# Requesting weight pieces two jobs ahead in the query and gate chunks of a two-layer decoder kernel

## The chip, the cores and the metric

The kernel runs on one core of a Trainium2 chip. The metric is the device time of one execution in microseconds (us). Five engines work side by side, each with its own instruction order: PE (TensorE, matrix products), DVE (VectorE), ACT (ScalarE), POOL (GpSimd) and SP (SyncE, which here issues every DMA). They meet through semaphores: an instruction waits until a named counter has reached a value.

## The reference, cut to what matters

A sequence of 1024 tokens of width 1024 passes two layers, each with a branch, a residual sum and a gated per-layer embedding, and a last norm. Layer 0's branch is latent attention. Layer 1, in which the change lies, is sparse attention:

```
q, k, v, qi, ki, wi, z = split(h @ w_in)       # h: the normalised residual stream, w_in: 1024 x 3144
q, k, qi, ki = rope(each)
score = sum over 8 indexer heads of wi * relu(qi . ki), causal
idx   = the 256 keys of largest score, for each query
o     = softmax attention of each query over its 256 keys (8 heads, 2 key/value heads)
y     = (o * silu(z)) @ w_out
```

Everything is float32. The set of 256 keys must be exact, so the kernel finds the 256th largest score of each query by a binary search over the 32 bits of the float.

## The kernel before, in words

**Products.** Each float32 operand is split into a high part that TensorE takes in one pass and the low remainder, and a product is three passes (lines 2050 to 2052: low by high, high by low, high by high). A projection is cut into chunks of 512 weight columns, and a chunk into 8 jobs. A query job makes 128 tokens by 512 columns, a gate job 128 columns by 512 tokens; either runs over the 8 row blocks d = 0 to 7 of the weight, so 24 matrix instructions of 512 columns.

**Weight pieces.** A chunk's weight comes in 8 pieces, one for each d, of 128 by 512 floats (256 KB). For a piece, SP loads it into one of three raw slots (line 1260 is SP's wait for the slot, that is for the split of the piece three before it; the DMA follows), POOL copies the high part (line 1398, CAST) and subtracts it from the piece for the low part (line 1401). Both parts go to a ring that holds two chunks, so that the next chunk's pieces arrive while this one computes. PE waits for piece d just before its three passes of that d, in the chunk's first job.

**The order around the change.** One Python function, `plan`, writes a list of steps, and each engine walks through the same list and emits what is its own of each step. So what SP does in a job has the order of the list: first the requests for weight pieces (`ahead`), then the job's own store: for a query job the rotated rows (line 1305, behind DVE's last rotation instruction), for a gate job the rows after ACT's SiLU (line 1296). A request that stands in job t is thus issued behind the store of job t-1.

**Where it runs.** Layer 1's input projection is taken in this order: the index columns, key and value, the first query chunk (called stage A here: it requests the pieces of the second query chunk), the second query chunk (stage B: it requests those of the first gate chunk), the first gate chunk (stage C: it requests those of the second gate chunk), the second gate chunk (stage D, which requests no input pieces). The first query chunk's own pieces are requested in the key and value jobs, by the same function.

**The search.** One bit of the 32 is searched in each of these jobs, and in some extra rounds between. For a bit, DVE counts the scores below a candidate for three of the query blocks (line 1945, three times) and prepares the next candidate (line 1949), ACT counts for the other three (line 1560, three times), then DVE does the job's own work: in a query job the rotation (lines 1681, 1682, 1685, 1686, from the PE result in PSUM), in a gate job one product with the row factors (line 1813). Then comes the end of the bit: line 1953 compares the counts (6 columns), line 1961 sets the next candidate (6 columns), and the next bit starts from it. When the 32 bits are done, DVE forms the exact threshold and the masks (lines 1966 to 2004), in stage D, between the row products of that stage, and the attention starts on PE.

**Results in PSUM.** PE's results go to a ring of four banks for these jobs; a bank is free again when DVE has taken the result out (lines 1682 and 1813), and PE waits for that before it starts the fourth job further on.

Of the kernel before, what the change touches and what calls it, by code (L numbers as in the profile page):

```python
# [31 lines left out]
KD = D // P  # L32
# [76 lines left out]
def plan():  # L109
# [35 lines left out]
    def w(chunk, d, shared=False):  # L145
        lay, i, name, src, c0, n, buf = chunk
        res = RES[buf]
        g = granules[0]
        granules[0] += 1
        first = (lay, i) == (0, 0)  # L150
        done = "w0" if first or shared and d % 2 else "w"
        ld = "first_ld%d" % FIRST_AT[g] if g in FIRST_AT else "raw_ld%d" % (g % RAW_SLOTS)
        incs = {done: 1, ld: 1}
        if first or shared:
            incs["w_hi"] = 1
        s = add("w_first" if first else "w_shared" if shared else "w", incs, src=src, d=d, c0=c0, cols=n, raw_free=raw_free(g),
                buf=buf, g=g, ld=ld, reader=read_by.get(res) if d == 0 else None)
        split_at.append((done, s.after[done]))
        w_after[(lay, i, d)] = split_at[g]
# [7 lines left out]
            return None  # L167
        return split_at[g - RAW_SLOTS if g - RAW_SLOTS >= KD else g % RAW_SLOTS]

    def ahead(chunk, job):  # L170

        for d in ([0, 1] if job == 0 else [job + 1] if job + 1 < KD else []):
            w(chunk, d)

    def small_piece(kind, res, k, **kw):
# [23 lines left out]
    def next_chunk(lay, i):  # L199
        at = [c[:2] for c in CHUNKS].index((lay, i)) + 1  # L200
        return CHUNKS[at] if at < len(CHUNKS) else None
# [16 lines left out]
    def proj(lay, i, job, freed, incs, **kw):  # L218
        c = chunk_of(lay, i)
        half = kw.pop("half", {"z": job // 4, "kpe": job, "kiwi": job}.get(c[2]))  # L220
        kw.setdefault("m", job % 4 if c[2] == "z" else 0)
        tiles = [job] if half is None else range(4 * half, 4 * half + 4)
        if "parts" not in kw:
            kw["parts"] = None
        begun = kw.get("begun")
        s = add("proj", dict(incs, a_full=1), ring=kw.pop("ring", "A"), jobs=0 if begun is not None else 1, freed=freed,
                lay=lay, chunk=i, name=c[2], cols=c[5],
                buf=c[6], job=job, half=half, w_ready=[w_after[(lay, i, d)] for d in range(KD)],
                act=max(lo_at[("act", t)] for t in tiles), **kw)
        if begun is not None:  # L230
            s.banks, s.free = [begun], [[]]
        read_by[RES[c[6]]] = ("a_full", s.after["a_full"])
        return s
# [18 lines left out]
    def z_chunk(lay, i, base, prefetch=True, extra=None):  # L252
        for job in range(8):
            st = search_begin() if lay else None
            if prefetch:
                ahead(next_chunk(lay, i), job)
            slot = job % 2
            if lay == 0:
                proj(lay, i, job, ["zr"], {"zr": 1, "zs": 1, "z_st%d" % slot: 1}, slot=slot, base=base)
            else:  # L260
                proj(lay, i, job, ["zr"], {"zr": 1, "zs": 1, "z_st%d" % slot: 1}, slot=slot, base=base, rb=rows_at[job // 4],
                     side_read=now["found"], ring="B" if base and job == 7 else "A")
                gate_free[slot] = now["z_st%d" % slot]
                search_end(st)
            if extra:
                extra(8 * (base // CW) + job)

    def rope_job(lay, i, job, slot, extra_inc=None, **kw):
        inc = {"rot_in": 1, "rot": 1}
        inc.update(extra_inc or {})  # L270
        return proj(lay, i, job, ["rot"], inc, slot=slot, **kw)
# [130 lines left out]
    def pe_load(h):  # L402
        return add("pe_load", {"pe_ld%d" % (h % 2): 1}, h=h, stored=(now["pe_st0"], now["pe_st1"]),
                   reader=now["a_full"]).after["pe_ld%d" % (h % 2)]
    pe_w = []
    z_chunk(0, 2, 0, extra=z0_extra)
    z_chunk(0, 3, CW, prefetch=False, extra=z0_extra)


# [383 lines left out]
    def search_begin():  # L793

        if bits:
            first = not now["cand"]
            st = add("bit", {"cand": 1 if first else 0, "tally": len(ACT_TILES)}, bit=bits.pop(0), first=first)
            for b in (6, 7):
                bank_free[b] = bank_free[b] + [("tally", st.after["tally"])]
            return st  # L800

    def search_end(st):

        if st:
            add("bit_end", {"cand": 1}, bit=st.n["bit"], tally=st.after["tally"])
# [4 lines left out]
    for t in range(KV_EARLY, T):  # L810
        for job in range(KV_EARLY) if t == KV_EARLY else ():
            ahead(next_chunk(1, 2), job)
        ahead(next_chunk(1, 2), t)
        st = search_begin()
        kv_job(t)
        search_end(st)
        if t == 5:
            search()
    for i in (3, 4):
        for t in range(T):  # L820
            ahead(next_chunk(1, i), t)
            slot = t % 2
            st = search_begin()
            rope_job(1, i, t, slot, extra_inc={"st%d" % slot: 1}, base=(i - 3) * CW, st_before=now["st%d" % slot])
            search_end(st)
# [48 lines left out]
    k0 = add("k0_load", {"k0_ld": 1}, stored=q_stored)  # L874
    add("silu_room", {}, rot=now["rot"])
    z_chunk(1, 5, 0, extra=z_extra)
    z_chunk(1, 6, CW, prefetch=False, extra=z_extra)
    while after_bits:
# [74 lines left out]
def build(nc, x_t, in_cols, p, positions, w_in0, q_norm, kv_norm, w_uq, w_uk, w_uv, w_out0, w_in1, w_out1,  # L953
          ple_proj, ple_gate, final_norm, freqs, out):
    steps, total = plan()
    weights = {"mla_in": w_in0, "dsa_in": w_in1, "out0": w_out0, "out1": w_out1,
               "gate0": ple_gate[0], "gate1": ple_gate[1]}
# [1374 lines left out]
```

How the kernel before makes its waits and increments, by code:

```python
        @block.sync  # L1213
# [6 lines left out]
                    sp.dma_start(frq[:], freqs.partition_broadcast(P)).then_inc(sem["const_ld"], 16)  # L1220
                    sp.dma_start(pos_i[:], positions.rearrange("b (t p) -> p (b t)", p=P),
                                 allow_slow_non_contiguous=True).then_inc(sem["const_ld"], 16)
                    sp.dma_start(t2[:, 0:RANK], q_norm.partition_broadcast(P)).then_inc(sem["lat_ld"], 16)
                    sp.dma_start(t2[:, RANK:2 * RANK], kv_norm.partition_broadcast(P)).then_inc(sem["lat_ld"], 16)
                elif k == "x_split":
                    d, half = n["d"], n["half"]
                    sp.dma_start(x_at(d, half), x_t[d * P:(d + 1) * P, half * CW:(half + 1) * CW]
                                 ).then_inc(sem["x_ld%d" % (half * KD + d)], 16)
                elif k == "pe_split":
                    sp.wait_ge(sem["lo"], s.after["lo"])
                    t = n["t"]
                    for part in range(2):
                        for u in range(2):
                            sp.dma_start(pe_dram[part * 64:(part + 1) * 64, u::2, t * P:(t + 1) * P],
                                         in4(turned_at(t)[u * 64:(u + 1) * 64, part * CW:(part + 1) * CW])
                                         ).then_inc(sem["pe_st%d" % (t % 2)], 16)
                elif k == "qi_split":
                    sp.wait_ge(sem["lo"], s.after["lo"])
                    for part in range(2):
                        for u in range(2):
```

## Time and profile before

| | before |
|---|---|
| median of 3 runs (lowest, highest) | 1292.19 us (1290.57, 1292.65) |
| the profiled execution's own time | 1293.26 us |
| its span, first to last instruction | 1291.5 us |
| PE busy | 1269.8 us, 98% |
| DVE, ACT, POOL busy | 814.7 (63%), 594.9 (46%), 509.6 us (39%) |
| granted clock of TensorE, mean | 0.998 of full |

The time of one execution is the span and 1.76 us around it. Busy shares are averages over stages that differ; a busy PE includes matrix instructions whose ends are modelled. Times in the rows are counted from the start of the span. In a timeline row the two numbers are start and duration, then engine, line, operation, what is written and read, and in brackets how long the engine had been idle and what ended that.

### The profile page before, as it was taken

To read this page: it belongs to the slowest core of one execution; us is meant where nothing else is said; L and a number is where in the kernel's file an instruction comes from. 1 tells how busy PE (TensorE), PEld (TensorE's weight loads), DVE (VectorE), ACT (ScalarE), POOL (GpSimd) and SP (SyncE) were. 2 spreads that over 40 slices of the span, in tenths; PEclk is the share of its full clock that TensorE was granted. 3 is DMA by queue.
4 is the path that set the end of the run, shared out by engine and by line. 5 is a ranking of instruction groups with operands and counts; after the bars stand their busy time and mean duration, and the time that the engine had idled before them with its cause. 6 is when DMAs were issued, how large, how long until landed. Compare 5 with 4: busy or idle time off the path is not lost.

```text
span 1291.5 us, 19427 instructions
## 1 busy us (share of the span) xinstructions
PE 1269.8 (98%) x6746; PEld 1089.2 (84%) x6746; DVE 814.7 (63%) x1587; ACT 594.9 (46%) x1173; POOL 509.6 (39%) x690
## 2 busy tenths in 40 slices
PE   9999999999999999999999999999899999999997
PEld 8888889999998888888888887887789998888885
DVE  7444545555556736546888789989878776344233
ACT  8422145454454214213355566684666664134222
POOL 1631044554546633333410523232566657432200
PEclk9999999999999999999999999999999999999999
DMA  6232432121112432322321323243222212431123
GB/s 211 76 114 82 123 114 67 49 74 50 57 33 66 131 98 82 98 72 80 110 67 42 98 85 104 89 128 99 92 82 83 74 43 73 139 106 41 50 65 90
DMA packets 94640, 111.16 MB, mean 86 GB/s; under 512 B 10193, under 2 KB 56529, under 8 KB 94545
## 3 DMA queue, kind: packets, MB, share of 16 engines
q1 hardware_dynamic: 94544, 109.92, 27.6%
q8 instruction: 57, 0.93, 0.3%
q14 instruction: 39, 0.31, 0.1%
HBM read 78.96 MB, written 27.79 MB: 83 GB/s over the span
## 4 chain that ended last, share of the span: by engine, by line
PE 79%; DVE 13%; ACT 5%; issue 2%; POOL 0%; DVEq 0%; POOLq 0%; ACTq 0%
PE psum L2050 22%; PE psum L2051 22%; PE psum L2052 22%; PE psum L2288 5%; ACT psum L1560 4%; DVE gz L1945 3%; PE psum L2272 3%; DVE act_lo L1673 2%; PE psum L2256 2%; DVE p L1681 1%; DVE psum L1682 1%; PE psum L2114 1%; DVE bits_u L1961 1%; DVE cs L2000 1%; DVE bits_u L1953 1%
## 5 line engine op out<-in xcount | busy, mean ns | idle before, releaser
L2050 PE MATMUL psum<-act_hi,ring_lo 128*128 128x512 f32 x640 | 251.6, 393 | 2.6 <-POOL ring_lo L1401 1.6
L2052 PE MATMUL psum<-act_hi,ring_hi 128*128 128x512 f32 x640 | 249.3, 390 | 0.0
L2051 PE MATMUL psum<-act_lo,ring_hi 128*128 128x512 f32 x640 | 249.2, 389 | 0.0
L1398 POOL CAST ring_hi<-raw 128x512 fp32r<-128x512 f32 x120 | 81.6, 680 | 347.6 <-DMA raw<-in_dsa_w_in 176.5
L2050 PE MATMUL psum<-ring_hi,act_lo 128*128 128x512 f32 x432 | 170.0, 394 | 2.2 <-POOL ring_lo L1401 2.2
L2051 PE MATMUL psum<-ring_lo,act_hi 128*128 128x512 f32 x432 | 169.0, 391 | 0.0
L2052 PE MATMUL psum<-ring_hi,act_hi 128*128 128x512 f32 x432 | 168.9, 391 | 0.0
L1401 POOL TENSOR_TENSOR ring_lo<-raw,ring_hi 128x512 fp32r<-128x512 f32 x120 | 161.8, 1348 | 9.7
L1673 DVE TENSOR_TENSOR act_lo<-psum,act_hi 128x512 fp32r<-128x512 f32 (+2 forms) x228 | 124.9, 574 | 57.6 <-ACT act_hi L1463 31.2
L2050 PEld LDWEIGHTS psum<-act_hi,ring_lo 128*128 128x128 f32 x640 | 120.2, 188 | 28.5 <-POOL ring_lo L1401 2.1
L2052 PEld LDWEIGHTS psum<-act_hi,ring_hi 128*128 128x128 f32 x640 | 120.2, 188 | 25.5
L2051 PEld LDWEIGHTS psum<-act_lo,ring_hi 128*128 128x128 f32 x640 | 120.3, 188 | 24.1
L1433 POOL TENSOR_TENSOR small<-small 128x1 f32<-128x1 f32 x128 | 70.5, 551 | 157.7 <-ACT p L1642 105.6
L2050 PE MATMUL psum<-act_hi,act_lo 128*128 128x256 f32 (+3 forms) x416 | 126.0, 303 | 0.6 <-DVE act_lo L1673 0.4
L1463 ACT ACTIVATE act_hi<-psum 128x512 fp32r<-128x512 f32 (+1 forms) x196 | 88.8, 491 | 79.0 <-PE psum L2288 78.4
L2051 PE MATMUL psum<-act_lo,act_hi 128*128 128x256 f32 (+3 forms) x416 | 122.9, 295 | 0.0
L2052 PE MATMUL psum<-act_hi 128*128 128x256 f32 (+3 forms) x416 | 122.5, 295 | 0.0
L1560 ACT ACTIVATE psum<-xr,bits_u 128x768 f32<-128x768 f32 (+2 forms) x96 | 97.2, 1013 | 52.4 <-DVE bits_u L1961 41.7
L2050 PEld LDWEIGHTS psum<-ring_hi,act_lo 128*128 128x128 f32 x432 | 81.7, 189 | 19.4 <-POOL ring_lo L1401 2.6
L2052 PEld LDWEIGHTS psum<-ring_hi,act_hi 128*128 128x128 f32 x432 | 81.6, 189 | 17.3
L2051 PEld LDWEIGHTS psum<-ring_lo,act_hi 128*128 128x128 f32 x432 | 81.7, 189 | 16.5
L1642 ACT ACTIVATE p<-p,small 128x896 f32<-128x896 f32 (+7 forms) x86 | 67.1, 780 | 42.3 <-DVE small L2014 31.7
(313 smaller groups left out, 2554.4 us busy)
## 6 DMA issues: line engine op xcount, KB each, us to landing
raw<-in_dsa_w_in SPq DMA_DIRECT2D x48, 256.0 KB, 3.1
gz<-z_scratch SPq DMA_DIRECT2D x16, 512.0 KB, 3.4
raw<-in_ple_w_gate SPq DMA_DIRECT2D x32, 256.0 KB, 3.1
raw<-in_mla_w_in SPq DMA_DIRECT2D x19, 256.0 KB, 3.0
xr<-in_x_t SPq DMA_DIRECT2D x16, 256.0 KB, 6.1
z_scratch<-gz SPq DMA_DIRECT2D x16, 256.0 KB, 2.1
raw<-in_mla_w_out SPq DMA_DIRECT2D x16, 256.0 KB, 3.0
p<-in_x_t SPq DMA_DIRECT2D x16, 256.0 KB, 3.0
```

What stands on the lines that cost most here:

```text
L1398: last = nc.gpsimd.tensor_copy(dst, src[:, c0:c0 + cols])
L1401: last = nc.gpsimd.tensor_tensor(dst, src[:, c0:c0 + cols], hi.bitcast(F32), ALU.subtract)
L1433: linked(nc.gpsimd.tensor_tensor(one_over, sm[:, n["ps"]:n["ps"] + 1], minus_one, ALU.pow))
L1463: nc.scalar.activation(dst, src, ACT.Copy).then_inc(sem["hi"], 1)
L1560: nc.scalar.activation(bank(6, (t + 1) * P), score_at(t), ACT.Sign, bias=u_cand.bitcast(F32)[:, i:i + 1], scale=-1.0, accum_out=cnt[:, i:i ...
L1642: nc.scalar.activation(rows[ps][:, 0:keys], rows[ps][:, 0:keys], ACT.Exp, bias=nb[:, ps:ps + 1], scale=-1.0, accum_out=sm[:, ps:ps + 1]).t ...
L1673: nc.vector.tensor_tensor(dst, src, hi.bitcast(F32), ALU.subtract).then_inc(sem["lo"], 1)
L1945: linked(nc.vector.tensor_scalar(gz[:, 0:(t + 1) * P], score_at(t), cand[:, i:i + 1], 0.0, ALU.is_lt, ALU.add, accum_out=cnt[:, i:i + 1]))
L2050: nc.tensor.matmul(dst, lhs(1), rhs(0), start=start, stop=False)
L2051: nc.tensor.matmul(dst, lhs(0), rhs(1), start=False, stop=False)
L2052: return nc.tensor.matmul(dst, lhs(0), rhs(0), start=False, stop=stop)
L2288: last = nc.tensor.transpose(bank(b)[:, i * P:(i + 1) * P], rows[n["ps"]][:, c:c + P], ident[:])
```

## The change

`ahead(chunk, job)` requested pieces 0 and 1 of the next chunk in job 0 and piece t+1 in each job t from 1 to 6. It gets a parameter `lead`. With `lead` 2 it requests pieces 0, 1 and 2 in job 0 and piece t+2 in each job t from 1 to 5; jobs 6 and 7 request nothing. Stages A, B and C use 2 (`1 + lay` is 2 in layer 1, and 1 in layer 0). The calls in the key and value jobs, which pass no lead, stay at 1, and so do layer 0's. The pieces, their raw slots and their split are the same.

```
-    def ahead(chunk, job):
-
-        for d in ([0, 1] if job == 0 else [job + 1] if job + 1 < KD else []):
+    def ahead(chunk, job, lead=1):
+
+        for d in (range(lead + 1) if job == 0 else [job + lead] if job + lead < KD else []):
             w(chunk, d)
...
         for job in range(8):
             st = search_begin() if lay else None
             if prefetch:
-                ahead(next_chunk(lay, i), job)
+                ahead(next_chunk(lay, i), job, 1 + lay)
...
     for i in (3, 4):
         for t in range(T):
-            ahead(next_chunk(1, i), t)
+            ahead(next_chunk(1, i), t, 2)
             slot = t % 2
```

## Rows read from the trace of the kernel before

**Rows 1.** Waits of PE, 706 to 926 us: in total, times, longest.

```profile
PE psum L2050 <- POOL ring_lo L1401: 3.8, 2, 2.2
PE psum L2050 <- DVE p L1813: 1.8, 1, 1.8
```

**Rows 2.** Timeline of PE: start, duration, instruction, idle before.

```profile
789.51 0.50 PE L2050 MATMUL psum<-ring_hi,act_lo 128*128 128x512 f32 x1 [2.19 <-POOL ring_lo L1401]
...
878.49 0.50 PE L2050 MATMUL psum<-act_hi,ring_lo 128*128 128x512 f32 x1 [1.64 <-POOL ring_lo L1401]
...
916.92 0.47 PE L2050 MATMUL psum<-act_hi,kpe_lo 128*128 128x512 f32 x1 [1.80 <-DVE p L1813]
```

**Rows 3.** Timeline of SP and POOL, late pieces of stages A and C.

```profile
783.47 1.30 POOL L1401 TENSOR_TENSOR ring_lo<-raw,ring_hi 128x512 fp32r<-128x512 f32 x1
...
784.56 0.42 SPq L1260 DMA_DIRECT2D raw<-in_dsa_w_in  x1
...
788.19 1.27 POOL L1401 TENSOR_TENSOR ring_lo<-raw,ring_hi 128x512 fp32r<-128x512 f32 x1
...
873.64 1.30 POOL L1401 TENSOR_TENSOR ring_lo<-raw,ring_hi 128x512 fp32r<-128x512 f32 x1
...
877.16 1.27 POOL L1401 TENSOR_TENSOR ring_lo<-raw,ring_hi 128x512 fp32r<-128x512 f32 x1
```

**Rows 4.** Chain of waits, shares by line, 753 to 837 and 837 to 881 us.

```profile
by line: DVE gz L1945 43.8%; DVE p L1681 13.2%; DVE psum L1682 11.8%; DVE p L1685 8.0%; DVE p L1686 5.9%; DVE bits_u L1961 5.4%; DVE bits_u L1953 5.3%; DVE bits_u L1949 3.8%; issue 3.0%
...
by line: ACT psum L1560 77.8%; DVE bits_u L1961 9.5%; issue 5.5%; DVE bits_u L1953 4.6%; ACT p L1578 1.4%; DVE p L1685 1.0%; DVE p L1686 0.8%; ACT L1578 0.1%; DVEq L1952 0.1%
```

**Rows 5.** Timeline of DVE: first results of stages B and D, last of D.

```profile
797.54 0.69 DVE L1681 TENSOR_TENSOR p<-psum,cs 128x512 f32<-128x512 f32 x1
...
881.24 0.69 DVE L1813 TENSOR_TENSOR p<-psum,z_row 128x512 f32<-128x512 f32 x1
...
924.04 0.69 DVE L1813 TENSOR_TENSOR xr<-psum,z_row 128x512 f32<-128x512 f32 x1 [0.45 <-PE psum L2052]
```

**Rows 6.** Groups of DVE by form, 760 to 797 and 801 to 837.6 us: count, busy, mean ns.

```profile
L1953 DVE TENSOR_TENSOR bits_u<-small 128x6 uint32<-128x6 f32 x7 | 2.6, 375 | 0.0
...
L1961 DVE SCALAR_TENSOR_TENSOR bits_u<-bits_u 128x6 uint32<-128x6 uint32 x7 | 2.1, 307 | 0.2
L1953 DVE TENSOR_TENSOR bits_u<-small 128x6 uint32<-128x6 f32 x7 | 2.0, 284 | 0.0
...
L1949 DVE TENSOR_SCALAR bits_u<-bits_u 128x6 uint32<-128x6 uint32 x7 | 1.5, 212 | 0.2
```

**Rows 7.** Timeline of DVE and POOL: 6-column instructions beside POOL's.

```profile
820.83 1.29 POOL L1401 TENSOR_TENSOR ring_lo<-raw,ring_hi 128x512 fp32r<-128x512 f32 x1
...
820.99 1.15 DVE L1961 SCALAR_TENSOR_TENSOR bits_u<-bits_u 128x6 uint32<-128x6 uint32 x1
...
848.69 1.30 POOL L1401 TENSOR_TENSOR ring_lo<-raw,ring_hi 128x512 fp32r<-128x512 f32 x1
...
849.29 0.72 DVE L1949 TENSOR_SCALAR bits_u<-bits_u 128x6 uint32<-128x6 uint32 x1
```

**Rows 8.** Timeline of DVE and POOL in stage A: the rhythm, job 0's pieces.

```profile
758.70 1.30 POOL L1401 TENSOR_TENSOR ring_lo<-raw,ring_hi 128x512 fp32r<-128x512 f32 x1
...
761.04 0.17 DVE L1949 TENSOR_SCALAR bits_u<-bits_u 128x6 uint32<-128x6 uint32 x1
...
784.07 0.72 DVE L1953 TENSOR_TENSOR bits_u<-small 128x6 uint32<-128x6 f32 x1
...
789.61 0.16 DVE L1953 TENSOR_TENSOR bits_u<-small 128x6 uint32<-128x6 f32 x1
```

**Rows 9.** Timeline of SP, DVE and POOL in stage C.

```profile
848.09 0.69 SPq L1260 DMA_DIRECT2D raw<-in_dsa_w_in  x1
...
858.45 0.69 DVE L1813 TENSOR_TENSOR p<-psum,z_row 128x512 f32<-128x512 f32 x1
...
876.60 0.50 DVE L1953 TENSOR_TENSOR bits_u<-small 128x6 uint32<-128x6 f32 x1 [0.24 <-ACT psum L1560]
```

## The prediction

> **What bounds the kernel now.** I read the share of busy time first, and it misleads: PE is all but fully busy over the whole span. I then read the waits of PE from the end of the key and value jobs to the start of the attention. PE stands still twice for a weight piece, 3.8 us in total, and once for DVE, 1.8 us [rows 1]. The timeline places them. At 789.51 PE takes row block d = 7 of the second query chunk's first job after 2.19 us of idling; at 878.49 it does the same in the second gate chunk, after 1.64 us [rows 2]. Both follow the last piece's subtraction on POOL within 0.1 us: 788.19 + 1.27 = 789.46, and 877.16 + 1.27 = 878.43 [rows 3]. These two waits are what an earlier request takes away.
>
> Whether they set the end is told by the chain of waits. From 753 to 837 us no line of PE stands in it: it is DVE's counting (line 1945, 43.8%), the rotation and the 6-column steps of the search. From 837 to 881 us it is ACT's counting (line 1560, 77.8%) and DVE's 6-column steps [rows 4]. PE runs ahead of them. The delayed d = 7 of the second query chunk's first job starts at 789.51 and, being three passes, is over about 1 us later [rows 2], but DVE takes that result up at 797.54 [rows 5]: PE leads by 7 us. For the second gate chunk the lead is smaller: d = 7 starts at 878.49, is over about 1 us later, and DVE takes the result at 881.24, 1.8 us after that. And at 916.92 PE waits 1.80 us for DVE to free a bank [rows 2]. Whatever PE gains before that moment it stands still there.
>
> **The change, part by part.** *The two waits of PE.* Piece 7 of a chunk takes the place in the order that piece 6 has now. Piece 6 is ready at 783.47 + 1.30 = 784.77 in stage A and at 873.64 + 1.30 = 874.94 in stage C [rows 3]. PE wants d = 7 at 789.51 - 2.19 = 787.32 and at 878.49 - 1.64 = 876.85. The pieces are early by 2.5 and 1.9 us, so both waits go: 3.83 us less idling on PE. Their worth on the path is 0 as I take it, because DVE has 7 and 1.8 us of other work in front and PE waits for DVE at 916.92. If that cover were gone they would be worth the whole 3.83 us; these are the two ends. The idling then shows at the bank wait: 1.80 + 3.83 = 5.6 us.
>
> The Trainium skill, in "Perfetto Trace Analysis", section "Optimization Strategies", advises keeping the matrix engine busy and first relieving what it waits for. By that rule the sum would be -3.8 us. The trace speaks against it here, since the chain in rows 4 has no PE in it; it is the first rival below.
>
> *Where POOL works.* This is the part that can touch the path. The three 6-column instructions of the search are stretched when POOL is at work. Line 1961 at 820.99 takes 1.15 us and ends at 822.14, where POOL's subtraction ends (820.83 + 1.29 = 822.12); line 1949 at 849.29 takes 0.72 us and ends at 850.01, as a subtraction does at 849.99 [rows 7]. Unhindered they take 0.16 to 0.17 us [rows 8]. Behind its first job stage A has 7 of line 1953 with a mean of 375 ns, which is 7 x 0.215 = 1.5 us lost to such hits. Stage B has 7 each of lines 1961, 1953 and 1949 with 307, 284 and 212 ns, so 7 x (0.137 + 0.124 + 0.042) = 2.1 us [rows 6]. All of it is on the path. The same pieces are split after the change, at other moments, so these hits are dealt anew.
>
> The rhythm in A and B can be worked out. Line 1953 starts at 784.07, is stretched by 0.72 - 0.16 = 0.56, and starts again at 789.61 [rows 8]: the unhindered period is 5.54 - 0.56 = 4.98 us. The request goes out at 784.56, 0.49 us after the first of the two, and its subtraction ends at 789.46, 5.39 us after it [rows 3]. So a piece asked for after an unhindered line 1953 ends 0.41 us into the next one, and the next job, late by that, goes free: hits of about 0.43 and 0 take turns. A piece costs DVE some 0.2 us on average, and the last one of stage A, as the 0.16 at 789.61 shows, cost nothing.
>
> *Piece 2 now comes with pieces 0 and 1.* In stage A piece 1 ends at 758.70 + 1.30 = 760.00 [rows 8], so piece 2 occupies POOL to about 761.95 (two instructions of 1.9 us together). Line 1949 at 761.04 falls into it and is held until then: +0.74 us. The following hits of stage A, walked through with the rhythm, are 0, 0.43, 0, 0.43, 0 and none for jobs 6 and 7. Balance of stage A: 0.74 + 0.86 - 1.5 = +0.1 us. In stage B the first job goes the same way (+0.74) and 0.86 follow, while the 2.1 of today hold an odd large one, 1.15 - 0.17 = 0.98 at 820.99 [rows 7]. Balance: 1.6 - 2.1 = -0.5 us. In stage C the last piece goes from job 6, and with it the hit at 876.60 (0.50 - 0.16 = 0.34 [rows 9]); piece 4, now requested as soon as piece 1 is split, comes right behind piece 3, and I estimate that its end reaches 0.2 us into a line 1953. Balance: -0.15 us. Bounds: in each stage the change takes away or adds one hit beyond this; the largest seen is 0.98 (rows 7), and a hit can be no longer than a subtraction lasts, 1.30 - 0.17 = 1.13. So three stages give -0.6 with ends of about -3.5 and +2.8. I take -0.6, from the walk.
>
> *SP and the raw slots.* Each of stages A to C issues 8 requests as before; only their order against the stores changes. Piece 3 waits in SP's queue for the split of piece 0, and behind it now stands job 1's store instead of job 2's. In A and B that split ends within 0.2 us of the moment SP arrives. In stage C SP is held for it until 848.09 even today, with the store already out [rows 9]; now the store of job 1 leaves at about 848.5. Its buffer is next written by job 3's product at 858.45 [rows 9], so 10 us cover 2 to 3: cost 0, and if the cover were gone, at most the delay of about 1.5 us. POOL's own work is the same.
>
> Sum: 0 for PE, +0.1 - 0.5 - 0.15 on DVE, 0 on SP: -0.6 us. Against the profiled execution's own 1293.26 us (span 1291.5 and 1.76 around it) that is 1292.7. That execution lay 1.07 us above the median of the runs, 1292.19; on the median's scale I predict 1291.6 us.
>
> **Rivals.** *PE's waits count.* If the chain is wrong and PE sets the pace across the stage borders, 3.83 us come back: 1288.4 us. For it: the two waits are real, and DVE waits 0.45 us for PE at 924.04 [rows 5]. Against it: that product is the one PE could start only after the bank wait of 916.92.
>
> *The locks multiply (slower).* The place is line 1961 in the long stages: if the train of subtractions slips by some 0.2 us, they start just behind line 1953 instead of ending in it, and each then holds line 1961 for its full length, as at 820.99: 0.98 us a hit instead of about 0.2 on average. It decides from four such hits more than today (4 x 0.8 = 3.2): 1295.4 us. For it: such a hit exists, and the pieces bunched at a stage's start shift the train. Against it: it stands alone in stage B, and the rhythm pulls the train back, since a held line 1953 delays the next request too.
>
> *The hits thin out.* The same deal falls well, one large hit less in each of three stages: 3 x 0.98 = 2.9 on top of the walk's -0.6, 1288.7 us.
>
> *The change doesn't do what it says.* If each request only waited longer for its raw slot, the last pieces would be no earlier and PE's waits would stay: 1292.2 us. Rows 3 speak against it: the last two pieces of stage A are split 4.7 us apart (784.77 and 789.46), so the slot of piece 7, freed by the split of piece 4, is free long before.
>
> **How the numbers follow.** About 0.2% of this kernel, 2.6 us, is what a measurement can tell from no change. Forecast (no PE gain, hits dealt anew): 0.78; the change without effect: 0.03; both within 0.2%. PE's waits count: 0.07; the hits thin out: 0.04; together 0.11 faster. The locks multiply: 0.08 slower. The range of 8 in 10 goes from 1289.6, which leaves most of the two faster rivals out, to 1294.2, which leaves the slower one out.
>
> **What would show it.** Right: in the trace after, PE no longer waits for line 1401 at these two places, its bank wait near 917 grows to 5 or 6 us, and the chain from 753 to 881 has no PE lines. Line 1949 beside piece 2's subtraction in A and B is stretched by about 0.7. The hits of rows 6, counted the same way, come to some 1.6 us in either stage. Wrong: the DVE result at 797.54 or 881.24 moves forward by 2 us or more with PE, or the hits of the two stages together move by over 2.6 us.

## The result, and the profile after

| | before | after |
|---|---|---|
| median time, 16 runs each | 1292.61 us | 1294.94 us |
| lowest to highest | 1290.57 to 1293.71 | 1293.10 to 1296.55 |
| ratio, 95% interval | | 1.0018 [1.0011, 1.0025] |
| profiled execution, own time (span) | 1293.26 (1291.5) | 1293.10 (1291.2) |
| granted clock, mean over a run | 0.996 to 0.999 (the 89 runs timed beside the experiments) | 0.995 to 0.997 |

The change makes the kernel slower by 0.18%, some 2.3 us. The forecast was 1291.6 us, and the measured median lies above the forecast's range. The profiled execution of after is the fastest of its 16, 1.8 us below their median, while that of before lies 0.65 us above its own median. The two spans therefore look alike. What they are good for is a comparison place by place.

The first view is PE's waits from 706 to 926 us (in total, times, longest), the counterpart of [rows 1]. The two waits for POOL's weight pieces are gone, and the one for DVE has grown from 1.8 to 4.5 us:

```profile
PE psum L2050 <- DVE p L1813: 4.5, 1, 4.5
```

PE's timeline at the places of [rows 2]: row block d = 7 of the second query chunk's first job now starts at 786.93 with no wait ahead of it. PE's idling now stands at the bank wait:

```profile
786.93 0.39 PE L2050 MATMUL psum<-ring_hi,act_lo 128*128 128x512 f32 x1
...
915.22 0.77 PE L2050 MATMUL psum<-act_hi,kpe_lo 128*128 128x512 f32 x1 [4.50 <-DVE p L1813]
...
917.92 0.60 PE L2050 MATMUL psum<-act_hi,ring_lo 128*128 128x512 f32 x1
...
919.52 0.39 PE L2050 MATMUL psum<-act_hi,ring_lo 128*128 128x512 f32 x1
```

Look at the durations behind the wait. In before the matmul behind the bank wait took 0.47 us [rows 2]; here it takes 0.77, the next six about 0.6, and only from 918.6 on 0.39 again. The one at 919.52 is the 13th behind the wait, 4.30 us after the first. In before the 13th is this one, 2.84 us after the first (919.76 - 916.92):

```profile
919.76 0.39 PE L2050 MATMUL psum<-act_hi,ring_lo 128*128 128x512 f32 x1
```

The same matmuls thus take 1.46 us longer. The view by stretches tells why. Its columns are the stretch, its length, PE's busy time with its instructions, PE's granted clock, and the DMA share with GB/s. First before, then after:

```profile
915.00:920.00 5.00, 3.20 (x15) 1.00 0.52 153
```

```profile
915.00:920.00 5.00, 4.78 (x15) 0.66 0.65 210
```

From 915 to 920 PE takes 15 matmuls in either kernel, in 3.20 us before and in 4.78 after. In finer stretches of after the granted clock is 0.50 from 915 to 917, that is 1.2 GHz, 0.66 from 917 to 919, and again 1.00, 2.4 GHz, from 919 on. PE had stood still for 4.50 us ahead of the fall and was busy throughout ahead of the rise.

DVE's rows tell what this costs. They are the counterpart of the last of [rows 5], and begin with before's second to last row product:

```profile
916.09 0.68 DVE L1813 TENSOR_TENSOR p<-psum,z_row 128x512 f32<-128x512 f32 x1
```

```profile
914.38 0.69 DVE L1813 TENSOR_TENSOR p<-psum,z_row 128x512 f32<-128x512 f32 x1
...
923.80 0.69 DVE L1813 TENSOR_TENSOR xr<-psum,z_row 128x512 f32<-128x512 f32 x1 [0.92 <-PE psum L2052]
```

The product at 914.38 frees the bank on which PE stands. DVE gets there 1.71 us earlier than in before. The last product, 923.80 against 924.04, is only 0.24 us earlier: between the two lie 9.42 us after, and 7.95 us before (924.04 - 916.09). So 1.47 us are lost in this one stretch. Nothing is won or lost behind it: span minus the start of the last product is 1291.5 - 924.04 = 367.5 us in before, 1291.2 - 923.80 = 367.4 in after, and 367.3 to 367.5 in every kernel below. The time of a run can thus be read as three terms: when DVE comes to its second to last product (**arrival**), how long PE then needs to the last one (**distance**), and 367.4 us (with 1.8 around the span).

The chain of waits from 915 to 926 shows who sets that distance: PE's three passes hold 78% of it.

```profile
by line: PE psum L2050 29.0%; PE psum L2051 24.4%; PE psum L2052 24.3%; ACT act_hi L1463 7.9%; DVE xr L1813 6.4%; ACT xr L1578 5.7%; DVE p L1813 5.6%; issue 1.7%
```

### The profile page after: what moved, and what is told of

The parts are those of the page before. It is cut to its first block, busy times and chain, and to the rows that moved or that the text cites. A ratio compares the mean times of both kernels' runs of the same rounds, so it can differ in the third digit from the quotient of the medians.

```text
span 1291.2 us, 19427 instructions
## 1 busy us (share of the span) xinstructions
PE 1270.9 (98%) x6746; PEld 1090.5 (84%) x6746; DVE 811.4 (63%) x1587; ACT 594.7 (46%) x1173; POOL 508.9 (39%) x690
## 4 chain that ended last, share of the span: by engine, by line
PE 79%; DVE 13%; ACT 5%; issue 2%; POOL 0%; DVEq 0%; POOLq 0%; ACTq 0%
PE psum L2050 22%; PE psum L2052 22%; PE psum L2051 22%; PE psum L2288 5%; ACT psum L1560 4%; DVE gz L1945 3%; PE psum L2272 3%; DVE act_lo L1673 2%; PE psum L2256 2%; DVE p L1681 1%; DVE psum L1682 1%; PE psum L2114 1%; DVE cs L2000 1%; DVE p L1685 1%; DVE bits_u L1953 1%
```

## The experiments

The theory is that the short waits, each harmless, gather into one wait behind which PE's clock falls, and that PE is on the path there (the clock theory). The rival is that the new order of requests delays DVE, by POOL's hits or by SP, and that the clock is a side effect (the order theory). Both predict a slower kernel. They differ in what happens if PE is given useless matmuls to do instead of standing still.

### The changed kernel again, timed more closely (e1_again)

No edit. 

> The changed kernel once more, for a second profile and runs on the same chip as the next three. Theory 1 (the saved idling is gathered into one long wait, and TensorE's clock falls behind it): PE waits 4 us or more for DVE's line 1813 near 915 us, the granted clock is near 0.5 in the 2 to 4 us behind that wait and 1.00 through the stages before it, and the median is 1.5 to 3 us above the kernel before. Theory 2 (the new order of requests costs DVE and ACT time, and the first profile was a lucky one): DVE's second to last row product of the second gate chunk comes 2 us or more later than the 916.09 of before, and the clock has little to do with it.

Measured: 1295.38 us, ratio to before 1.0019 [1.0011, 1.0028]. Its profiled execution is a typical one (1294.87). PE and DVE there:

```profile
916.27 0.76 PE L2050 MATMUL psum<-act_hi,kpe_lo 128*128 128x512 f32 x1 [4.50 <-DVE p L1813]
```

```profile
915.44 0.69 DVE L1813 TENSOR_TENSOR p<-psum,z_row 128x512 f32<-128x512 f32 x1
...
925.61 0.69 DVE L1813 TENSOR_TENSOR xr<-psum,z_row 128x512 f32<-128x512 f32 x1 [1.82 <-PE psum L2052]
```

```profile
916.00:918.00 2.00, 1.73 (x4) 0.50 0.56 167
918.00:920.00 2.00, 2.00 (x6) 0.50 0.98 339
920.00:922.00 2.00, 2.00 (x8) 0.73 0.05 18
```

The same 4.50 us of wait, and a longer fall: 0.50 for four us. The distance is 925.61 - 915.44 = 10.17, so it costs 10.17 - 7.95 = 2.22 us here. The cost of the fall differs between executions of one kernel. One wait for a weight piece is left in this execution, 0.96 us in the second gate chunk.

### Matmuls in the place of the wait (e2_pad and e7_pad_again)

```
+                if qb == order[1]:
+                    at = ring_at["B"] % 4 + 4
+                    add("pad", count=14, bank=at, need=list(bank_free[at]))
...
+                elif k == "pad":
+                    for name, v in n["need"]:
+                        pe.wait_ge(sem[name], v)
+                    for _ in range(n["count"]):
+                        nc.tensor.matmul(bank(n["bank"]), ones_r[:], w_at(0, 1, 0, 0, CW), start=True, stop=True)
```

The 14 matmuls stand ahead of the product that waits for the bank, and nobody uses their result. 

> The changed kernel with 14 extra matrix instructions of 512 columns (14 x 0.227 = 3.2 us) on PE, written to a bank whose content is overwritten afterwards, placed in front of the product that waits for DVE near 915 us; nothing else is changed and the result is the same. Theory 1: the wait shrinks from 4.5 to about 1.3 us, the clock stays at 1.00, and the time falls by 1.5 to 3 us against the changed kernel, to the kernel before or up to 1.5 us below it (1291 to 1292.6). Theory 2: the padding hides in idle time and changes nothing: still 2 us above the kernel before.

Measured: 1293.6 us, 1.001 [1.0001, 1.0018]; the changed kernel, timed with it, is 1.8 us above it (e1_again). The same kernel was timed again on another occasion. 

> The changed kernel with 14 extra matrix instructions in front of the wait near 915 us, once more, against the kernel before with padding on the same chip: with the clock out of play in both, what is left between the two is the order of the requests alone. Clock theory alone: they are equal within 0.5 us. Clock and lock hits: the changed one is 0.5 to 1.5 us slower.

Measured: 1292.41 us, 0.9993 [0.9984, 1.0002]. Here PE and DVE read (line numbers are 3 higher; the first row is the 14 matmuls):

```profile
912.11 3.38 PE L2155 MATMUL psum<-ring_hi,ones_r 128*128 128x512 f32 x14
916.78 0.47 PE L2053 MATMUL psum<-act_hi,kpe_lo 128*128 128x512 f32 x1 [1.29 <-DVE p L1816]
```

```profile
915.95 0.69 DVE L1816 TENSOR_TENSOR p<-psum,z_row 128x512 f32<-128x512 f32 x1
...
923.91 0.69 DVE L1816 TENSOR_TENSOR xr<-psum,z_row 128x512 f32<-128x512 f32 x1 [0.46 <-PE psum L2055]
```

The first matmul takes 0.47 us again and the distance is 7.96 us, before's. In e2_pad's profiled execution it is 7.93. The mean granted clock of all 11 runs of e7_pad_again is 0.998 or 0.999; all 27 of the changed kernel (the result and e1_again) have 0.997 or less. More work for PE makes the changed kernel faster; by the order theory it would have changed nothing. The two medians disagree, though, on what is left beside before: +1.3 and -0.2 us.

e2_pad's profiled execution is its slowest, 1295.63 us, without a fall of the clock at the bank. There DVE arrives at 918.49 only. It is 1.5 us behind after's profile at the end of stage B and 4.1 us at the first result of stage D. In stage C line 1953 (1956 here) has these 10 instructions from 838 to 881 us (count, busy, mean ns); in after's profile the 10 take 2.3 us:

```profile
L1956 DVE TENSOR_TENSOR bits_u<-small 128x6 uint32<-128x6 f32 x10 | 5.2, 523 | 4.3 <-ACT psum L1563 4.3
```

So a late arrival can cost as much as the fall does, in a single execution.

### Matmuls in the kernel before (e5_before_pad)

The same edit on before, with 8 matmuls. 

> The kernel before with 8 extra matrix instructions of 512 columns (8 x 0.227 = 1.8 us) on PE in front of the product that waits for DVE near 916 us; requests as before, result the same. Clock theory: the kernel before waits 1.8 us there on most executions and now and then longer; with the padding the clock stays near 0.998 in every run, and the time is 0 to 1 us below the kernel before. The rival, that padding itself costs PE time on the path: +0.5 to 1.8 us.

Measured: 1292.45 us, 1.0 [0.9991, 1.001], distance 7.96. Where the clock doesn't fall, the matmuls are worth nothing. So what they win in the changed kernel is not a gain that the kernel before would have had as well.

### A longer wait in the kernel before, without the change (e6_less_work)

```
-                        for d in range(KD):
+                        d0 = 4 if (n["lay"], n["chunk"], n["job"]) == (1, 6, 1) else 0
+                        for d in range(d0, KD):
...
```

Requests are those of before. Half of one product (12 of 24 matmuls of the second gate chunk's second job) is left out, so PE comes to the bank wait 2.7 us earlier. 

> The kernel before, requests as before, with 12 of the 24 matrix instructions of the second gate chunk's second job left out (half of that product is missing from its output): 2.7 us less work on PE, off the chain. Clock theory: PE reaches the wait near 916 us 2.7 us earlier and idles 4.5 us there in one piece, the granted clock falls to near 0.5 behind it, DVE's last row product of the stage comes 9.4 to 10.2 us behind the one before it instead of 7.95, and the kernel is 1 to 2.5 us SLOWER with less work. Rival (the order of requests makes the loss, the clock does not): 0, or faster by up to 1 us.

Measured: 1294.78 us, 1.0018 [1.001, 1.0027]: slower, with less to do, and by as much as the change. PE, DVE and the stretches:

```profile
916.17 0.74 PE L2050 MATMUL psum<-act_hi,kpe_lo 128*128 128x512 f32 x1 [4.13 <-DVE p L1813]
```

```profile
915.34 0.69 DVE L1813 TENSOR_TENSOR p<-psum,z_row 128x512 f32<-128x512 f32 x1
...
924.90 0.69 DVE L1813 TENSOR_TENSOR xr<-psum,z_row 128x512 f32<-128x512 f32 x1 [1.20 <-PE psum L2052]
```

```profile
916.00:918.00 2.00, 1.83 (x5) 0.55 0.62 167
918.00:920.00 2.00, 2.00 (x7) 0.60 0.99 344
```

The distance is 924.90 - 915.34 = 9.56 us. This is the strongest of the experiments: no request was moved, PE alone comes earlier, and between the medians lies a loss as large as that of the change (2.2 us, of which 1.61 are the distance in this execution).

The same trace has a second fall. It lies behind the wait for the last piece of stage A, at a point up to which this kernel does what before does:

```profile
789.47 0.50 PE L2050 MATMUL psum<-ring_hi,act_lo 128*128 128x512 f32 x1 [1.83 <-POOL ring_lo L1401]
```

```profile
790.00:792.00 2.00, 2.00 (x6) 0.50 0.37 132
```

So a short wait is no sure protection: in before's profile 2.19 us at this place were followed by 1.00. PE leads DVE by 7 us here, and the arrival, 915.34, is not later than before's.

### The early request, but PE held back elsewhere (e8_hold)

```
+                    for _ in range({(1, 4, 1): 10, (1, 6, 1): 7}.get((n["lay"], n["chunk"], n["job"]), 0)):
+                        nc.tensor.matmul(bank(b), ones_r[:], w_at(0, buf, 0, 0, CW), start=True, stop=True)
```

The changed kernel, with 10 and 7 useless matmuls at the second job of stages B and D, about the 2.19 and 1.64 us that PE gained there. 

> The changed kernel with 10 extra matrix instructions (2.3 us) at the start of the second query chunk's second job and 7 (1.6 us) at the start of the second gate chunk's second job, which hold PE back by what its two waits took before; nothing stands near 915 us. Clock theory: PE's wait there is 1.5 to 3 us, the distance of DVE's last two row products is 7.95 us, and the time is as with the padding in front of the wait (1292.5 to 1293.6). Rival (what costs is the order of requests alone): as the changed kernel, 1295.

Measured: 1292.12 us, 1.0 [0.9991, 1.0009]. In its profile the bank wait is 0.77 us and the distance 922.63 - 914.67 = 7.96. The matmuls need not stand at the wait. It is enough that PE doesn't get there so early. Seven of the 11 runs, at a mean clock of 0.998, lie from 1290.9 to 1292.8 us; the other four, at 0.997, from 1293.3 to 1294.7. Whether the clock fell at the bank in those four is not shown.

### Half of the change (e3_query and e4_gate)

```
 e3_query:  -                ahead(next_chunk(lay, i), job, 1 + lay)
            +                ahead(next_chunk(lay, i), job)
 e4_gate:   -            ahead(next_chunk(1, i), t, 2)
            +            ahead(next_chunk(1, i), t)
```

e3_query asks two jobs ahead in stages A and B alone, e4_gate in stage C alone. 

> Two jobs ahead only in the two query chunks (stages A and B); the first gate chunk (stage C) asks one job ahead as before. Theory 1: the wait of 2.19 us at the second query chunk is gone, and PE waits that much longer for the last piece of the second gate chunk, near 876 us: 1.64 + 2.2 = 3.8 us in one piece, which may itself be followed by a low clock; the wait near 915 us stays near 1.8 us. PE has 1.8 us of lead there, so 0 to +2 us against the kernel before. Theory 2: two thirds of the cost, +1.5 us, with the clock at 1.00.

> Two jobs ahead only in the first gate chunk (stage C). Theory 1: the wait of 2.19 us stays at the second query chunk, that of 1.64 us goes, and PE waits about 1.8 + 1.6 = 3.4 us near 915 us; +0.5 to +2.5 us if the clock falls behind that, 0 if it does not. Theory 2: one third of the cost, +0.8 us, with the clock at 1.00.

Measured: e3_query 1292.5 us, 1.0001 [0.9993, 1.001]; e4_gate 1293.42 us, 1.0006 [0.9996, 1.0015]. In e3_query the wait for the last piece of stage C remains and is joined by the gain of stage A. The clock falls there instead:

```profile
873.90 0.50 PE L2050 MATMUL psum<-act_hi,ring_lo 128*128 128x512 f32 x1 [0.59 <-POOL ring_lo L1401]
...
877.44 0.80 PE L2050 MATMUL psum<-act_hi,ring_lo 128*128 128x512 f32 x1 [2.58 <-POOL ring_lo L1401]
```

```profile
877.00:879.00 2.00, 1.56 (x4) 0.56 0.30 111
879.00:881.00 2.00, 2.00 (x7) 0.59 0.00 0
```

At the bank it then waits 0.3 us only, the distance is 7.96, and the time is before's: a fall of the clock that lies where PE runs ahead of DVE costs nothing that the runs show.

e4_gate lies between before and after. Its profiled execution, 1291.47 us, has a bank wait of 3.23 us and no fall:

```profile
915.02 0.47 PE L2050 MATMUL psum<-act_hi,kpe_lo 128*128 128x512 f32 x1 [3.23 <-DVE p L1813]
```

```profile
915.00:917.00 2.00, 1.98 (x9) 1.00 0.64 180
```

The DMA share is 0.64 here and was 0.65 from 915 to 920 in after, so DMA traffic by itself doesn't slow the matmuls.

Its other executions differ. The five fastest of twelve, 1290.4 to 1292.3 us, have a mean granted clock of 0.997 to 0.999, and the four slowest, 1295.2 to 1295.8, of 0.995 to 0.996. That the slow ones fall at the bank is likely but not shown: only the one profile was taken, and the mean of a run also holds the kernel's last stretch, where PE has little to do (from 1280 to 1290 us the clock is 0.77 in this profile and 0.99 in e1_again's).

### POOL's splits moved out of DVE's way (e9_sync and e10_sync_pad)

The order theory's other half, the hits, can be tried by itself: POOL splits pieces 3 to 7 only after DVE has ended the bit of the same job (line 1961), and so beside the counting of the next.

```
+            w(chunk, d, hold=now["cand"] + 1 if lead == 2 and job else None)
...
+                    if n.get("hold"):
+                        pool.wait_ge(sem["cand"], n["hold"])
```

> The changed kernel in which POOL starts the split of pieces 3 to 7 of stages A to C only when DVE has ended the bit of the same job (a wait for the counter of line 1961), so that the two POOL instructions (1.9 us) lie beside DVE's counting (2.4 us) and not beside its 6-column steps. Both theories of the lock hits: hits beside pieces 3 to 7 vanish, 2 to 3.5 us less on DVE over the three stages. Clock theory: DVE comes to the wait near 915 us earlier, PE idles 1 to 2.5 us there instead of 4.5, so the clock stays at 1.00 and the cost of the dip goes as well: 1289 to 1291 us, 1.5 to 3.5 us below the kernel before. If hits are not worth what the walk says: no lower than the changed kernel with padding, 1292.4.

Measured: 1289.87 us, 0.9981 [0.9972, 0.999], faster than both kernels. In stage A, from 762 to 797 us (line numbers are 2 higher), a POOL pair and DVE's groups by form (count, busy, mean ns), then PE and DVE at the bank:

```profile
768.01 0.61 POOL L1400 CAST ring_hi<-raw 128x512 fp32r<-128x512 f32 x1 [2.97 <-DVE bits_u L1963]
768.70 1.30 POOL L1403 TENSOR_TENSOR ring_lo<-raw,ring_hi 128x512 fp32r<-128x512 f32 x1
```

```profile
L1963 DVE SCALAR_TENSOR_TENSOR bits_u<-bits_u 128x6 uint32<-128x6 uint32 x7 | 1.2, 166 | 0.2
L1955 DVE TENSOR_TENSOR bits_u<-small 128x6 uint32<-128x6 f32 x7 | 1.1, 158 | 0.0
```

```profile
912.23 0.47 PE L2052 MATMUL psum<-act_hi,kpe_lo 128*128 128x512 f32 x1 [2.84 <-DVE p L1815]
```

```profile
913.00:915.00 2.00, 2.00 (x6) 0.50 1.01 298
```

```profile
911.39 0.68 DVE L1815 TENSOR_TENSOR p<-psum,z_row 128x512 f32<-128x512 f32 x1
...
920.95 0.69 DVE L1815 TENSOR_TENSOR xr<-psum,z_row 128x512 f32<-128x512 f32 x1 [1.34 <-PE psum L2054]
```

No instruction of these two groups is stretched any more (0.158 and 0.166 us; line 1949 keeps its one hit beside piece 2). In stage C hits are left: line 1961 takes 1.24 us once beside the first pieces, which are not held. DVE arrives at 911.39, 3.0 us earlier than in after's profile, of which 1.1 us were there at the end of stage A's first job, ahead of the first held piece: line 1961 of that job starts at 756.68, in after at 757.76. From that instruction to the arrival it is 154.7 us here, 156.6 in after and 158.0 in before. The clock falls all the same, behind 2.84 us of wait, and the distance is 920.95 - 911.39 = 9.56. So with 6 matmuls ahead of the bank wait as well:

> The same with 6 extra matrix instructions (1.4 us) in front of the wait near 915 us. Clock theory: within 0.5 us of the run without padding if PE idles under 2.5 us there; 1 to 2 us faster than it if some of its executions still have a dip.

Measured: 1289.45 us, 0.9976 [0.9967, 0.9985], the fastest of all. PE works through the place at full clock, and the distance is 7.93 us:

```profile
910.00:915.00 5.00, 3.57 (x17) 1.00 0.19 69
915.00:920.00 5.00, 5.00 (x24) 1.00 0.60 193
```

Its 0.4 us below e9_sync are less than the spread of either, although the distance is 1.6 us shorter; its profiled arrival, 913.39, is 2.0 us later. That delay was there at the end of stage A's first job (line 1961 at 759.18, 2.5 us later); from there to the arrival it is 154.2 us, so both executions bear out the shorter way. What the 6 matmuls are worth by themselves stays open.

## Why the prediction was wrong

**What failed: the worth of PE's waits.** The prediction put it at 0, with 3.83 us faster as the other end, and said of the idling that it "then shows at the bank wait: 1.80 + 3.83 = 5.6 us". It does show there, but not for nothing: behind it PE is slower, and the kernel loses 1.5 to 2.2 us by that. Neither the sum nor a rival had such a term. The step looked at whether PE's idling was covered, and not at what PE does behind it. In before's profile idling in three pieces of 1.6 to 2.2 us left the granted clock at 1.00; in after's most of it in one piece of 4.5 us was followed by 0.50. What makes the fall cost time is the place: it is the one where PE's matmuls set the end. The falls at 790 us (e6_less_work) and 878 us (e3_query) lie where PE leads and cost nothing that shows. The words "whatever PE gains before that moment it stands still there" were right. It did more than stand still. The row that should have warned is among those the prediction rests on: DVE waits 0.45 us for PE at 924.04 [rows 5], so behind the bank wait PE has no lead to lose anything from. The prediction set this row aside because that product starts only behind the bank wait; that is just where a slower PE counts.

The size: 1.47 us in the one profiled execution of after, 2.22 in the other. Against this stand 2.3 us between the medians, or 2.9 against the 0.6 faster that was forecast. Whether the remainder of up to 1 us is a longer fall in other executions or the new order of requests is not settled, as e2_pad and e7_pad_again disagree on it. Nor do the profiles settle it: from line 1961 of stage A's first job to the arrival it is 157.1 to 158.0 us in the three with the old order (before, e5_before_pad, e6_less_work), and 156.5 to 161.0 in the five with early requests (after, e1_again, e2_pad, e7_pad_again, e8_hold). The three kernels in which the requests are early and the distance is short (these two and e8_hold) have ratios of 1.001, 0.9993 and 1.0, on average no loss.

The Trainium skill, in "Perfetto Trace Analysis", section "Matmul Optimizations", says that the matrix engine scales its power with utilization, and that matmuls should therefore run back to back. The traces here agree with the direction of it (0.50 behind 4.50 us of wait).

The section that the prediction cites, "Optimization Strategies" of "Perfetto Trace Analysis" in the Trainium skill, speaks of relieving the engines "that are blocking the critical path". By [rows 4] PE's waits for POOL were not on it, so the -3.8 us do not follow from that advice.

**The size of the gathered wait** was 4.50 us and not 5.6. PE arrives there at 915.22 - 4.50 = 910.72 against 916.92 - 1.80 = 915.12 in before, 4.4 us earlier; DVE came 1.7 us earlier too, and 1.80 + 4.40 - 1.70 = 4.50. The sum also had a slip. With the first wait gone PE wants the last piece of stage C 2.19 us earlier as well, at 876.85 - 2.19 = 874.66, and the prediction has that piece ready at 874.94, so by its own numbers the second wait doesn't go whole. After's profile has no wait there, but e1_again's has 0.96 us, e2_pad's 1.26 and e7_pad_again's 1.36.

**DVE's hits in stages A and B** came as worked out in their sum. The groups of after from 760 to 797 us, the counterpart of [rows 6], and then those of 801 to 837.6:

```profile
L1953 DVE TENSOR_TENSOR bits_u<-small 128x6 uint32<-128x6 f32 x7 | 2.0, 292 | 0.0
L1949 DVE TENSOR_SCALAR bits_u<-bits_u 128x6 uint32<-128x6 uint32 x7 | 1.9, 276 | 0.2
...
L1953 DVE TENSOR_TENSOR bits_u<-small 128x6 uint32<-128x6 f32 x7 | 2.1, 296 | 0.0
L1949 DVE TENSOR_SCALAR bits_u<-bits_u 128x6 uint32<-128x6 uint32 x7 | 1.9, 276 | 0.2
```

Stage A: 7 x (0.292 - 0.16) + 7 x (0.276 - 0.17) = 1.7 us, predicted 1.6. Stage B: 7 x (0.296 - 0.16) + 7 x (0.276 - 0.17) = 1.7, predicted 1.6. Their order was another. The walk of stage A had 0, 0.43, 0, 0.43, 0; line 1953, from 763.63 on and less 0.16, has 0, 0.38, 0.08, 0.31, 0.15. A line 1953 held to the prediction's 0.41 us also isn't stretched by 0.43 but by some 0.16 less, its unhindered length. The large hit of line 1949 beside piece 2 was predicted as +0.74 at 761.04. Here it is, 0.91 against 0.17 us, ending where POOL does (760.27 + 1.30 = 761.57):

```profile
760.27 1.30 POOL L1401 TENSOR_TENSOR ring_lo<-raw,ring_hi 128x512 fp32r<-128x512 f32 x1
...
760.69 0.91 DVE L1949 TENSOR_SCALAR bits_u<-bits_u 128x6 uint32<-128x6 uint32 x1
```

**Stage C** gained more than the 0.15 us of the walk. At the end of stage B DVE is 0.54 us ahead of before (line 1961 at 836.98 against 837.52), at its first result of stage D 1.71 us (879.53 against 881.24 [rows 5]):

```profile
879.53 0.69 DVE L1813 TENSOR_TENSOR p<-psum,z_row 128x512 f32<-128x512 f32 x1
```

So stage C gave 1.2 us. The walk left out line 1961 there. In before it is held three times, for 1.24, 0.61 and 1.25 us, and in after once, for 1.23 us (first two of before, then after's):

```profile
850.70 1.24 DVE L1961 SCALAR_TENSOR_TENSOR bits_u<-bits_u 128x6 uint32<-128x6 uint32 x1
...
864.00 1.25 DVE L1961 SCALAR_TENSOR_TENSOR bits_u<-bits_u 128x6 uint32<-128x6 uint32 x1
```

```profile
850.17 1.23 DVE L1961 SCALAR_TENSOR_TENSOR bits_u<-bits_u 128x6 uint32<-128x6 uint32 x1
```

So 0.98 us was not the largest hit in before's trace: these two of line 1961 lie 1.07 and 1.08 us above its unhindered 0.17. Two of its three hits in this stage are gone in after. One execution of each kernel can't tell how much of the gain is the change: e1_again arrives at 915.44 and e2_pad at 918.49 with the same requests as after.

**The chain** was read rightly. From 753 to 837 us it has no PE line after either, as in [rows 4], and from 837 to 881 it is ACT's counting with 77.8% again. SP's term of 0 held as well: from 755 to 882 us DVE waits for ACT's counting alone, 5.0 us in both kernels. The chain of after from 753 to 837:

```profile
by line: DVE gz L1945 43.8%; DVE p L1681 13.2%; DVE psum L1682 11.8%; DVE p L1685 8.0%; DVE p L1686 6.3%; DVE bits_u L1949 5.2%; DVE bits_u L1953 4.8%; DVE bits_u L1961 4.2%; issue 3.1%
```

**The rivals.** That PE's waits count was wrong in sign. That the hits multiply did not happen in after's profile; something like it, at line 1953 and not at 1961, stands in the one execution of e2_pad above. The slower side came from a mechanism that was not on the list, though the prediction's own "what would show it" was fulfilled in its first points: the waits for line 1401 gone, the bank wait longer (4.50 us, not the 5 to 6), the chain to 837 without PE, line 1949 stretched by 0.74. A list of signs that a slower kernel fulfils as well does not test the sum.

## What to carry to other kernels

A wait that isn't on the path may still be worth keeping where it is: before one is taken away, follow the idle time to the place where it gathers, look at the granted clock behind it, and ask whether the matmuls there set the end. Where they do, useless matmuls in the gap (e7_pad_again), or work that arrives less early (e8_hold), give back what the fall costs in the median. The bigger gain of this case lay elsewhere: splitting the weight pieces beside DVE's counting and not beside its 6-column steps, 0.19% below the kernel before (e9_sync; tried only together with the early requests).

## What the runs showed of the hardware

- Leaving out 12 matmuls, half of one product, made the kernel slower by 0.18% [0.10, 0.27] (e6_less_work), and 14 useless ones took the changed kernel from 1.0018 and 1.0019 of before to 1.001 and 0.9993 (e2_pad, e7_pad_again).
- The length of the wait alone does not decide. Behind 4.50, 4.13 and 2.84 us the clock fell to 0.50 or 0.55; behind 3.23 us (e4_gate) it stayed at 1.00; and behind 2.58 us with 0.59 us shortly before (e3_query) it fell to 0.56. Two waits of 1.83 us at the same place of the program, the last piece of stage A, went either way: 0.50 behind it in e6_less_work, 1.00 in e4_gate. What else goes into it was not found.
- POOL's subtraction stretches DVE's 6-column instructions (line 1949 from 0.17 to 0.91 us), but with the splits beside the counting (line 1945) DVE's work from 762 to 797 us had no such loss (e9_sync). With the same requests and the same work on DVE up to there, four executions arrive at 914.38, 915.44, 915.95 and 918.49 (after, e1_again, e7_pad_again, e2_pad). That is about as wide as the spread between the 16 runs of after, 3.5 us.
